# Linear attention over six prefix blocks: decayed keys times raw x rows, value weights applied once

**Profile.** How to read it: one execution, slowest core, us unless ns; L and a number is a source line. 1 busy time by engine, 2 the same in 40 slices (tenths; PEclk the granted TensorE clock), 3 DMA queues, 4 the chain that set the end, 5 groups by cost and what they waited for, 6 DMA issues and landing times. The chain is left out here.

```text
span 771.4 us, 12536 instructions; the slowest of 8 cores (753.6 to 771.4 us)
## 1 busy us (share of the span) xinstructions
PE 676.8 (88%) x4868; PEld 616.1 (80%) x4868; DVE 458.5 (59%) x933; ACT 373.3 (48%) x663; POOL 43.6 (6%) x44
## 2 busy tenths in 40 slices
PE   2559899978998999999899998568789999999995
PEld 0149888866897888989788987457689999999995
DVE  0084538746376595867758576765676666544544
ACT  0255724324453656454465654855455555543341
POOL 0300110002020110202011000000000000000000
PEclk9978999997999999999999998857878888899998
DMA  8867514341411313131141300111546555566661
GB/s 252 267 203 216 175 46 125 105 67 50 149 55 48 133 56 114 51 137 55 36 156 56 113 1 0 28 28 55 139 96 167 161 163 164 164 177 182 187 176 73
DMA packets 32309, 89.27 MB, mean 116 GB/s; under 512 B 4251, under 2 KB 12156, under 8 KB 31996
## 3 DMA queue, kind: packets, MB, share of 16 engines
q1 hardware_dynamic: 32252, 88.48, 38.6%
HBM read 86.46 MB, written 2.01 MB: 115 GB/s over the span
## 5 line engine op out<-in xcount | busy, mean ns | idle before, releaser
L1060 DVE TENSOR_TENSOR wring_l<-raw,wring_h 128x1024 fp32r<-128x1024 f32 x85 | 104.0, 1224 | 94.6 <-ACT wring_h L755 93.8
L755 ACT ACTIVATE wring_h<-raw 128x1024 fp32r<-128x1024 f32 x85 | 90.1, 1062 | 119.7 <-PE bank L1392 119.0
L1390 PE MATMUL bank<-h_h,wring_h 128*128 128x264 f32 (+1 forms) x424 | 131.0, 309 | 5.8 <-DVE h_l L1018 3.2
L1391 PE MATMUL bank<-h_h,wring_l 128*128 128x264 f32 (+1 forms) x424 | 128.8, 304 | 0.0
L1392 PE MATMUL bank<-h_l,wring_h 128*128 128x264 f32 (+1 forms) x424 | 128.8, 304 | 0.0
L1390 PE MATMUL bank<-wres_h,wring_h 128*128 128x264 f32 (+2 forms) x352 | 104.2, 296 | 0.0
L1391 PE MATMUL bank<-wres_h,wring_l 128*128 128x264 f32 (+2 forms) x352 | 102.8, 292 | 0.0
L1392 PE MATMUL bank<-wres_l,wring_h 128*128 128x264 f32 (+2 forms) x352 | 102.7, 292 | 0.0
L1390 PEld LDWEIGHTS bank<-h_h,wring_h 128*128 128x128 f32 x424 | 90.5, 213 | 8.2 <-issue 6.7
L1391 PEld LDWEIGHTS bank<-h_h,wring_l 128*128 128x128 f32 x424 | 90.6, 214 | 0.1
L1392 PEld LDWEIGHTS bank<-h_l,wring_h 128*128 128x128 f32 x424 | 90.5, 213 | 0.0
(11 more groups left out here) (224 smaller groups left out, 1318.1 us busy)
## 6 DMA issues: line engine op xcount, KB each, us to landing
raw<-w_in SPq DMA_DIRECT2D x64, 512.0 KB, 3.9
raw<-w_ada_in SPq DMA_DIRECT2D x44, 512.0 KB, 4.7
raw<-w_strips_in SPq DMA_DIRECT2D x17, 512.0 KB, 4.5
xin<-x_pre_in SPq DMA_DIRECT2D x7, 1024.0 KB, 6.1
raw<-w_out_in SPq DMA_DIRECT2D x8, 512.0 KB, 3.8
raw<-w_z_in SPq DMA_DIRECT2D x4, 400.0 KB, 4.6
xin<-x_own_in SPq DMA_DIRECT2D x1, 1328.0 KB, 15.3
xin<-x_res_in SPq DMA_DIRECT2D x1, 1056.0 KB, 6.3
```

The costliest lines, as they stand in the source:

```text
L755: act.activation(unit_halves(step)[0], raw[slot][:, 0:n], ACT.Copy).then_inc(w_hi, 1)
L1060: dve.tensor_tensor(lo, raw[slot][:, 0:n], hi.bitcast(F32), ALU.subtract).then_inc(raw_used, 1)
L1390: pe.matmul(out, w[0], x[0], start=first, stop=False)
L1391: pe.matmul(out, w[1], x[0], start=False, stop=False)
```

**Starting point.**

| | before |
|---|---|
| median of 3 runs | 767.67 us |
| profiled execution, its own time | 773.38 us |
| its span (slowest of 8 cores, core 3) | 771.4 us |
| spans of the 8 cores | 753.6 to 771.4 us |
| PE busy / PE weight load busy | 676.8 us (88%) / 616.1 us (80%) |
| DVE busy | 458.5 us (59%) |
| ACT busy | 373.3 us (48%) |
| HBM read | 86.46 MB, 115 GB/s over the span |

**Task.**

```python
hn = rmsnorm(x, ln1_g) * (1.0 + sc1) + sh1
z = hn @ w_in
(qa, ka, va, lra, ra, gb, xb, qc, kc, vc, bd, cd, xd) = split_cols(z)
log_alpha = log_sigmoid(lra @ gla_wa2 + gla_ba) / GLA_TAU
# per head, over the rows l of a chunk, with g = cumsum(log_alpha):
u = einsum('bclhk,bclhv->bchkv', kc * exp(g_end[:, :, None] - g), vc)   # kc, vc: here ka, va
s = exp(g_end) * s_before + u
o_a = einsum('bclhk,bckhv->bclhv', qa, s)
# the other three groups (RG-LRU, stick-breaking attention, short conv) read the same z
mix = concat([o_a, o_b, o_c, o_d]) @ w_out
x = x + g1 * mix
x = x + g2 * (square(relu(norm2(x) @ mlp_w1)) @ mlp_w2)
```

**Patch.** For prefix blocks 0 to 5 the value columns va are no longer made. Since va = hn @ w_va and hn is x scaled row by row and column by column plus a shift, the decayed keys (with each row's inverse RMS multiplied in) are multiplied by the raw rows of x, from a second copy laid out by token, and accumulated with the decay in `M` (128 by 1024); the shift's share is accumulated in `T` (128 by 1). In the last prefix block `M` is transposed, scaled, given the shift, split into high and low parts and multiplied by the va weights once. `z1` and `vc` of a block are merged into `zc` (ka, lra, vc: 400 columns), so a block has six slots instead of eight; the last block keeps eight.

```diff
-PRE_MAIN = [("strip", "xb", 0), ("strip", "xb", 1), ("z1", 0), ("z1", 1), ("strip", "kc", 0), ("strip", "kc", 1), ("vc", 0), ("vc", 1)]
-LAST_MAIN = PRE_MAIN[0:2] + PRE_MAIN[4:8] + PRE_MAIN[2:4]
+PRE_MAIN = [("strip", "xb", 0), ("strip", "xb", 1), ("zc", 0), ("zc", 1), ("strip", "kc", 0), ("strip", "kc", 1)]
+LAST_MAIN = PRE_MAIN[0:2] + PRE_MAIN[4:6] + [("vc", 0), ("vc", 1), ("z1", 0), ("z1", 1)]
...
+    at(12, ("rt", 0))
+    at(12, ("xtload", 0))
...
-        gla(g, b + 4, 1, wait=1)
+        at(b + 4, ("lrT", g))
+        at(b + 5, ("y", g))
+        at(b + 6, ("D", g), ("kd", g))
+        at(b + 7, ("um", g, 0), ("um", g, 1), ("ut", g))
+        if g + 1 < last:
+            at(b + 4, ("rt", g + 1))
+            at(b + 8, ("xtload", g + 1))
...
-            at(b + 7, ("rgsqrt", g - 1), ("rgscan", g - 1))
+            at(b + 5, ("rgsqrt", g - 1), ("rgscan", g - 1))
...
-        slot = NO + 1 + 3 * i // 2
+        slot = NO + 1 + 4 * i // 3
...
+    at(b + 2, ("tb",), ("mt", 0), ("mt", 1), ("mw",))
+    at(b + 4, ("sf",))
...
+            def load_tokens(g):
+                if g:
+                    sp.wait_ge(full, filled(("um", g - 1, 1)))
+                sp.dma_start(xt[:, :, :], a["x_tok"][g]).then_inc(xt_in, 16)
...
+            def zc(s, i):                                     # ScalarE
+                b = full_bank(("zc", s, i))
...
+                act.activation(kl[:, i, :], b[:, 0:P + RANK], ACT.Copy)
+                done(act.activation(vbuf[PIECE_NO[s] % 2][:, i, :], b[:, P + RANK:P + RANK + GW], ACT.Copy))
...
+                if s in range(NPRE - 1):                      # kd, VectorE
+                    for i in range(TPB):
+                        e = ed[:, i * P:(i + 1) * P]
+                        ins = stt(e, kl[:, i, 0:P], rtok[:, s % 2, 0, i:i + 1], e, ALU.mult, ALU.mult)
...
+            def um(s, c):                                     # VectorE
+                b, m = full_bank(("um", s, c)), M[:, 512 * c:512 * (c + 1)]
...
+                    done(stt(m, m, dec[:, 0, 0:1], b[:, :], ALU.mult, ALU.add))
...
+            def mt(c):                                        # VectorE
+                b = full_bank(("mt", c))
+                for i in range(4):
+                    k = 4 * c + i
+                    w = xt[:, 0, P * k:P * (k + 1)]
+                    chain.link(dve.tensor_scalar(w, xt[:, 1, P:2 * P], modT[:, 0, M_SH1 + k:M_SH1 + k + 1], None, ALU.mult))
+                    ins = stt(w, b[:, P * i:P * (i + 1)], gs1[:, 0, k:k + 1], w, ALU.mult, ALU.add)
+                done(ins)
...
+            def rt_(s):                                       # TensorE from here on
+                b = free_bank(("rt", s))
+                pe.wait_ge(rms_ok, BLOCK_NO[s] + 1)
+                for i in range(TPB):
+                    ins = pe.matmul(b[:, i:i + 1], rms[0:1, i * P:(i + 1) * P], ones[0:1, 0:1], start=True, stop=True)
+                filled_by(ins)
+            def um(s, c):
+                b = free_bank(("um", s, c))
+                pe.wait_ge(kd_ok, GLA_NO[s] + 1)
+                pe.wait_ge(xt_in, 16 * (s + 1))
+                for i in range(TPB):
+                    ins = pe.matmul(b[:, :], ed[:, i * P:(i + 1) * P], xt[:, i, 512 * c:512 * (c + 1)], start=(i == 0), stop=(i == TPB - 1))
+                filled_by(ins)
+            def ut(s):
...
+                for i in range(TPB):
+                    ins = pe.matmul(b[:, 0:1], ed[:, i * P:(i + 1) * P], rtok[:, s % 2, 1, i:i + 1], start=(i == 0), stop=(i == TPB - 1))
+            def mt(c):
+                b = free_bank(("mt", c))
...
+                    ins = pe.transpose(b[:, P * i:P * (i + 1)], M[:, P * k:P * (k + 1)], ident)
+            def sf():
+                b = free_bank(("sf",))
+                pe.wait_ge(slo_ok, 1)
+                w, x = [t[:, 0:D_MODEL] for t in wring], token_weights("va")
+                for k in range(KT):
+                    ins = thirds(b[:, 0:GW], [t[:, P * k:P * (k + 1)] for t in w], [t[:, k, :] for t in x], k == 0, k == KT - 1)
+                filled_by(ins)
```

More of the change, by code:

```diff
@@ L236, in schedule @@
             at(slot + 1, ("modt", m), *{4: [("modfin", 1)], 5: [("modfin", 2)]}.get(m, []))
-    b, end = NO + NG * last, NO + NG * NPRE
+    b = NO + NG * last
+    end = b + len(LAST_MAIN)
+    at(b + 2, ("tb",), ("mt", 0), ("mt", 1), ("mw",))
+    at(b + 4, ("sf",))
     at(b + 1, ("xres",))
@@ L292 @@
 assert len(set(PLAN)) == len(PLAN)
-BY_ACT = {"oCs", "z1", "lrT", "D", "gate", "as", "nrm", "oA", "oCt", "n2sum", "fsum", "hid"}
-BY_DVE = {"vc", "y", "u", "av", "wo", "prj", "modt"}
+BY_ACT = {"oCs", "z1", "zc", "lrT", "D", "gate", "as", "nrm", "oA", "oCt", "n2sum", "fsum", "hid"}
+BY_DVE = {"rt", "um", "ut", "tb", "mt", "sf", "vc", "y", "u", "av", "wo", "prj", "modt"}
 def bank_reader(step):
@@ L370, in build @@
         wring = [sb(f"wring_{h}", [P, NRING * UNIT], F32R) for h in "hl"]
-        n_res = RESIDENT * UNIT + KT * (Z1 + GW)
+        ZC = Z1 + GW
+        n_res = RESIDENT * UNIT + KT * ZC
         wres = [sb(f"wres_{h}", [P, n_res], F32R) for h in "hl"]
@@ L387, in build @@
         dec_own = sb("dec_own", [P, TPB, 3])
+        xt, M = sb("xt", [P, TPB, D_MODEL]), sb("M", [P, D_MODEL])
+        T, rtok = sb("T", [P, 1]), sb("rtok", [P, 2, 2, TPB])
         So, Ss = sb("So", [P, OWN // CHUNK, GW]), sb("Ss", [P, GW])
@@ L436, in build @@
             sem("conv_ok"), sem("ux_ok"), sem("rgexp_ok"), sem("rgu_ok"), sem("sqrt_ok"), sem("scan_ok"))
+        xt_in, diag_ok, w_T, shi_ok, slo_ok = sem("xt_in"), sem("diag_ok"), sem("w_T"), sem("shi_ok"), sem("slo_ok")
         y_ok, la_ok, ed_ok, kd_ok, s_ok, gla_ok = (
@@ L500, in last_use @@
         def last_use(s):
-            return ("strip", "qa", 0, "own") if s == "own" else ("z1" if s == NPRE - 1 else "vc", s, TPB - 1)
+            return ("strip", "qa", 0, "own") if s == "own" else ("z1", s, TPB - 1) if s == NPRE - 1 else ("strip", "kc", 1, s)
         def before(s):
@@ L518, in unit_halves, with token_columns @@
                 return [t[:, i * UNIT:(i + 1) * UNIT] for t in wres]
[L519 to L523, removed]
+            (x, e), many = ((0, Z1), 2) if split[1] == "z1" else ((Z1, ZC), 4)
+            return [t[:, split[2] * many:(split[2] + 1) * many, x:e] for t in token_columns()]
+        def token_columns():
+            return [t[:, RESIDENT * UNIT:n_res].rearrange("p (k n) -> p k n", k=KT) for t in wres]
         def strip_weights(name, j):
@@ L529, in token_weights, with like_unit @@
         def token_weights(kind):
-            at, n = (RESIDENT * UNIT, Z1) if kind == "z1" else (RESIDENT * UNIT + KT * Z1, GW)
-            return [t[:, at:at + KT * n].rearrange("p (k n) -> p k n", k=KT) for t in wres]
+            x, e = {"z1": (0, Z1), "vc": (Z1, ZC), "zc": (GW, ZC), "va": (0, GW)}[kind]
+            return [t[:, :, x:e] for t in token_columns()]
         def unit_len(split):
             return 2 * Z1 if split[1] == "z1" else UNIT
+        def like_unit(split, flat):
+            many = {"z1": 2, "vc": 4}.get(split[1])
+            return flat.rearrange("p (k n) -> p k n", k=many) if many else flat
         def ring_free(eng, split):
@@ L545, in ring_free @@
             if split[1] == "wo" and split[2] < NRING:
-                eng.wait_ge(full, filled(last_use(NPRE - 2)))
+                eng.wait_ge(full, filled(("sf",)))
         def gate_cols(s):
@@ L559, in last_update @@
             s = [x for x in GLA_NO if GLA_NO[x] == n][0]
+            if s in range(NPRE - 1):
+                return ("ut", s)
             return ("u", s, OWN // CHUNK - 1 if s == "own" else 0)
@@ L677, in _ @@
                 fetch(("mod", n))
-            walk(mod=lambda *s: next_raw(("mod",) + s), split=lambda *s: next_raw(("split",) + s), params=params, xload=load_block, kout=kout, vout=vout,
+            walk(mod=lambda *s: next_raw(("mod",) + s), split=lambda *s: next_raw(("split",) + s), params=params, xload=load_block, xtload=load_tokens, kout=kout, vout=vout,
                  past1=past1, xres=xres, scc=scc, n2sum=n2sum, fin=fin)
@@ L754, in split @@
                     ring_free(act, step)
-                act.activation(unit_halves(step)[0], raw[slot][:, 0:n], ACT.Copy).then_inc(w_hi, 1)
+                act.activation(unit_halves(step)[0], like_unit(step, raw[slot][:, 0:n]), ACT.Copy).then_inc(w_hi, 1)
             def sq(s, i):
@@ L777, in ssq @@
                     wait(act, t_ok, KT * BLOCK_NO[s])
+                    if BLOCK_NO[s] > 1:
+                        act.wait_ge(full, filled(("rt", s - 1)))
                     chain.link(act.activation(rms[:, 0:w], sum_bank[:, 0:w], ACT.Ln, scale=1.0 / D_MODEL, bias=eps))
@@ L833, in z1, with mw @@
                 done(act.activation(kl[0:r, i, :], b[0:r, GW:Z1], ACT.Copy))
+            def zc(s, i):
+                b = full_bank(("zc", s, i))
+                if i == 0:
+                    act.wait_ge(full, filled(last_update(GLA_NO[s] - 1)))
```

(110 more changed lines are left out.)

**Predicted.** TensorE was taken to bound the prefix blocks. Saving 14 us over six blocks, less the last block's added work, left -9 us (at best 758); about 9 us of new waits ate that, giving 768 us, range 751 to 788.

**Effect.** Slower: a run takes 3.3% more time than it did.

| | before | after |
|---|---|---|
| median | 769.14 us (4 runs) | 794.43 us (4 runs) |
| ratio of after to before | | 1.0334, 95% interval 1.0254 to 1.0414 |
| profiled execution, its own time | 773.38 us | 795.3 us |
| its span (slowest core) | 771.4 us (core 3) | 792.9 us (core 1) |
| PE busy | 676.8 us (88%) | 675.7 us (85%) |

The kernel became slower by 3.3%. It was forecast at 768 us with a range of 751 to 788, so the time lies outside the range.

The account below looks back on a forecast made before the run.

Parts of the forecast that it names:

- What bounds the prefix blocks: In the prefix blocks TensorE sets the pace, 44.2 of 45 us busy, with VectorE at 32.6 and ScalarE at 24.5.
- The sum of removed and added matmuls: TensorE work per prefix block: -5.8 - 0.9 + 3.4 + 0.9 = -2.4 us, over six blocks -14 us.
- I expect 1 to 2 us of new waits per block: At block ends TensorE waits for VectorE's last input parts: 1 to 2 us a block, about 9 us in all.
- strongest other side of 788 us: Block-end wait is the full 4 us, input load also late: 5 us a block, 30 in all; slower 0.27.
- the late input load: The input load, issued behind the last parts, reaches ScalarE late; with the 4 us wait, 5 us a block.
- The last block: Last block pays transposes (1.9 us), 24 matmuls (2.9 us) and some 5 us on VectorE, where TensorE is busy 39.9 of 60 us.
- the gain of 9 us: TensorE work over the prefix blocks and last block together: -9 us, at best 758 us, before new waits.

**Why the prediction was wrong.**

**What bounds the prefix blocks: right.** The prediction took TensorE as the engine that sets the pace, 44.2 us busy of 45, with little room for anything that makes it wait. With new waits of 24.1 us in blocks 1 to 5 those blocks grew from 229.4 to 251.3 us.

**The sum of removed and added matmuls: right in its terms, but less came of it.** Two value tiles out for 5.8 us a block, 3.4 us of M products in, net -2.4 us: from start to start in the traces, with the scan put behind the parts, they were 6.0 and 3.4 us, and with the old update, ut, rt and D net -2.1 us a block, 10.7 us over blocks 1 to 5. But TensorE's busy time there fell by only 5.8 us (221.6 to 215.9), though four modulation products (1.7 us) had left these blocks as well. The 480 strip matmuls of 256 columns, the same in both kernels, took 65.3 instead of 60.7 us from start to start; the traces do not separate how much of that is the lower clock behind the stops that were left (a mean of 0.98 instead of 0.99) and how much small waits between the parts. So blocks 1 to 5 took 226.7 us, only 2.7 us under the 229.4 us of before, with 4.8 us of boundary waits left.

**The step that failed: "I expect 1 to 2 us of new waits per block".** The mechanism was named (the next block's last parts stand behind the scan, and two tiles that lay between them and their reader are gone), even the 8 us of VectorE work against 4.5 us of TensorE work. The difference of these two is 3.5 us, and the sum then used 1 to 2. The measured waits were 3.8 to 5.4 us, 4.8 us on average. At the end of block 2 TensorE had its 4.5 us of work (291.0 to 295.5 us), but the part that it then needed was finished by VectorE at 300.8, 9.8 us after kc 1 and not 8. VectorE stood 1.45 us of that waiting for ScalarE's root, which had to load its table first (1.28 us and 0.63 us in the timeline), and everything behind the wait in its list came late as well. A wait of 4 us a block is what the prediction had priced, in its strongest other side of 788 us; the late input load that it added there, 1 us a block, is not in the trace, whose waits from 200 to 460 us name no load.

The Trainium skill, page "TensorE: Matmul & The Clock Gate", section "Architectural detail: the array is 16× 32×32, not 1× 128×128", calls the queues of ScalarE and VectorE strict FIFO. The trace agrees: putting the scan behind the parts in VectorE's list took the waits from 24.1 to 4.8 us.

**A term that was missing: the clock after the wait.** The sum had waits but not what follows them. Around one boundary the granted clock was 1.00, then 0.51 for 6.9 us, with 3.8 us of work in it, then 1.00 again; over blocks 1 to 5 the mean fell from 0.99 to 0.92. The same matmuls in the same blocks were 221.3 us busy with the waits and 215.9 us without most of them, so some 5.4 us in all. In the kernel before, with its parts merely made later, the same matmuls were 230.2 instead of 221.6 us busy. By the Trainium skill, same page, section "Part 1: The HAM clock gate", TensorE runs at 1.2 GHz when idle or cold and at 2.4 GHz when busy. The trace agrees with those two levels (0.51 and 1.00); here it also fell after some of the short stops.

**The last block: under-sized.** The prediction put 1.9 + 2.9 us of TensorE work there and let the rest vanish in a stretch with idle time. The block grew by 11.0 us (91.0 to 102.0) with TensorE's idle time unchanged (23.1 and 23.5 us). With the final product left out, it still took 97.1 us. Block 5's M, ut and D products (4.8 us from start to start, against 0.9 us of the old update) now fall into this block, and with them five modulation products (3.1 us) that the eight-slot plan had done earlier; that term was not in the sum. Over all seven blocks TensorE was busy 327.5 us before and 324.6 us with the scan put behind the parts (medians of the eight cores): 3 us less, where the sum had 9. So even with most of the boundary waits gone the gain of 9 us was not there.

**The main cause, outright.** The kernel became slower because dropping two of eight slots put the last VectorE steps of a block's input, behind a scan and a wait for ScalarE, directly ahead of their first TensorE reader: 24.1 us of new waits in five blocks and some 5.4 us of longer busy time at the lower clock around them. With the scan put behind those steps, and nothing else changed, the kernel went from 794.43 to 774.58 us, a ratio to the kernel before of 1.005 (1.0008 to 1.0091) instead of 1.0334. With the M products cut to 8 columns the waits stayed at 24.1 us and the ratio at 1.0233. And in the kernel before, with its tiles and parts merely placed so, the ratio was 1.0226. The second cause is the last block, +11 us, of which 4.7 us are the final product; what the first six blocks gain with the better order (5.5 us in block 0, whose length on the cores without an extra wait went from 35.8 to 30.3 us, and 2.7 us in blocks 1 to 5) is 8.2 us and so less than that, which is why even then the change wins nothing.

**What to carry to other kernels.**

When a change removes work from the bounding engine, look at what that work had been hiding: write down, for each product that the bounding engine needs next, when the other engine starts it and what stands ahead of it in that engine's list, waits for a third engine included. Take the difference at its full size, and allow for half speed in the work right behind a stop. If the difference is not zero, move the producer up or the unrelated steps behind it, before judging the arithmetic.

**What the hardware showed that was not expected.**

A stop of 1.35 us could be followed by a stretch at half clock. This is the kernel with the scan behind the parts, core 7, where TensorE stood from 371.5 to 372.8 us (windows view, granted clock last but two):

```profile
360.00:371.50 11.50, 11.23 (x94) 9.97 (x92) 10.41 (x30) 6.54 (x15) 0.00 (x0) 1.00 0.13 45
371.50:374.10 2.60, 1.11 (x6) 0.83 (x6) 2.27 (x6) 1.40 (x3) 0.00 (x0) 1.00 0.00 0
374.10:377.60 3.50, 3.45 (x13) 2.97 (x12) 1.97 (x4) 3.46 (x5) 0.00 (x0) 0.52 0.50 138
```

TensorE was busy for 3.45 of the 3.5 us at 0.52: the clock was down while it worked, not while it stood. But not every such stop had this behind it. In the same execution, on core 5, TensorE also stood for 1.35 us, until 292.2 us:

```profile
290.86:292.20 1.34, 0.00 (x1) 0.00 (x0) 1.20 (x4) 0.40 (x1) 0.00 (x0) 1.00 0.00 0
292.20:295.70 3.50, 3.26 (x21) 2.76 (x21) 1.86 (x4) 3.17 (x6) 0.00 (x0) 1.00 0.14 34
295.70:303.00 7.30, 7.30 (x55) 6.21 (x54) 4.94 (x12) 7.20 (x12) 0.00 (x0) 1.00 0.79 273
```

In the kernel before, core 3 stood for 2.8 us until 374.2 us and kept its clock, while on core 2 the granted clock was 0.75 in the 3.5 us behind a stop of 0.8 us. So the length of a stop alone does not tell whether the clock falls.

The wait at a boundary did not depend on how long TensorE's own work in the block was: with 10.3 us less of it over five blocks the five waits were the same to the tenth, 24.1 us. By the timeline of VectorE, its work for the last parts follows the copy of the block's last strip, so it starts earlier when that strip does.
